# A two-layer decoder trunk: the first two projection blocks interleaved by contraction halves, decay logits shared by ScalarE and VectorE, the low-rank projection on column groups

**Trace summary.** The page is one execution under the profiler, slowest core; times in us unless marked ns, Lnnn a source line. Parts: engine busy times, 40 slices in busy tenths (PEclk is TensorE's granted clock), DMA queues, the critical chain, the costliest instruction groups (busy, mean ns, idle before and its releaser), DMA issues.

```text
span 686.4 us, 9712 instructions
## 1 busy us (share of the span) xinstructions
PE 646.6 (94%) x3594; PEld 535.0 (78%) x3594; DVE 470.6 (69%) x702; ACT 338.4 (49%) x562; POOL 30.3 (4%) x44
## 2 busy tenths in 40 slices
PE   4789999999999999999997999989999999999997
PEld 2457866677789988998885666667779998999885
DVE  2358999696787877787886846685678844555446
ACT  3244632544854345435427756665585445443440
POOL 0011010000000000000000000000000000000000
PEclk9889999999999999999999999999999999999999
DMA  8999778554598877878935677760349555565501
GB/s 305 380 377 352 244 265 309 198 176 154 181 317 311 296 250 270 317 258 287 343 118 183 221 270 246 259 230 1 123 145 336 193 185 187 184 182 198 195 32 61
DMA packets 61492, 156.87 MB, mean 229 GB/s; under 512 B 4124, under 2 KB 5000, under 8 KB 61464
## 3 DMA queue, kind: packets, MB, share of 16 engines
q1 hardware_dynamic: 50584, 114.56, 48.3%
q0 software_dynamic: 10880, 41.95, 17.5%
HBM read 155.44 MB, written 1.05 MB: 228 GB/s over the span
## 4 chain that ended last, share of the span: by engine, by line
PE 77%; DVE 12%; ACT 6%; DMA 2%; issue 2%; SPq 1%; ACTq 0%; DVEq 0%; POOLq 0%
PE ps L428 16%; PE ps L429 15%; PE ps L430 15%; PE ps L582 8%; PE ps L581 8%; PE ps L580 8%; DVE w_lo L1186 3%; ACT w_hi L860 2%; PE ps L488 2%; DVE ada_acc L1204 1%; DMA rows<-in_ada_b_dram 1%; DMA ada_raw<-in_ada_w_dram 1%; DVE a_lo L1329 1%; PE ps L512 1%; PE ps L496 1%
## 5 line engine op out<-in xcount | busy, mean ns | idle before, releaser
L1186 DVE TENSOR_TENSOR w_lo<-w_raw,w_hi 128x1024 fp32r<-128x1024 f32 x192 | 232.4, 1222 | 140.7 <-ACT w_hi L860 140.5
L860 ACT ACTIVATE w_hi<-w_raw 128x1024 fp32r<-128x1024 f32 x192 | 200.4, 1057 | 222.7 <-PE ps L430 116.8
L428 PE MATMUL ps<-w_hi,a_hi 128*128 128x512 f32 x288 | 121.1, 421 | 20.1 <-DVE a_lo L1329 14.1
L580 PE MATMUL ps<-a_hi,w_hi 128*128 128x256 f32 x448 | 126.9, 283 | 0.0
L582 PE MATMUL ps<-a_hi,w_lo 128*128 128x256 f32 x448 | 126.8, 283 | 0.0
L581 PE MATMUL ps<-a_lo,w_hi 128*128 128x256 f32 x448 | 126.8, 283 | 0.0
L429 PE MATMUL ps<-w_lo,a_hi 128*128 128x512 f32 x288 | 116.0, 403 | 0.0
L430 PE MATMUL ps<-w_hi,a_lo 128*128 128x512 f32 x288 | 115.5, 401 | 0.0
L428 PE MATMUL ps<-w_hi,m_hi 128*128 128x512 f32 x256 | 100.7, 393 | 0.0
L429 PE MATMUL ps<-w_lo,m_hi 128*128 128x512 f32 x256 | 100.4, 392 | 0.0
L430 PE MATMUL ps<-w_hi,m_lo 128*128 128x512 f32 x256 | 100.3, 392 | 0.0
(11 more groups left out here) (158 smaller groups left out, 509.1 us busy)
## 6 DMA issues: line engine op xcount, KB each, us to landing
w_raw<-in_mlp_w_dram SPq DMA_DIRECT2D x64, 1024.0 KB, 5.4
ada_raw<-in_ada_w_dram POOLq DMA_DIRECT2D x40, 1024.0 KB, 6.0
w_raw<-in_gla_w_in_dram SPq DMA_DIRECT2D x12, 1024.0 KB, 11.1
w_raw<-in_moba_w_in_dram SPq DMA_DIRECT2D x12, 1024.0 KB, 6.3
ada_raw<-in_ada_w_dram SPq DMA_DIRECT2D x4, 1024.0 KB, 10.8
arena<-in_ada_w_dram SPq DMA_DIRECT2D x4, 1024.0 KB, 12.8
w_raw<-in_gla_w_out_dram SPq DMA_DIRECT2D x4, 1024.0 KB, 7.7
w_raw<-in_moba_w_out_dram SPq DMA_DIRECT2D x4, 1024.0 KB, 5.1
```

What stands on the lines that cost most here:

```text
L428: mm(out, hi, w_hi[:, slot, wc], start=first, stop=False)
L580: mm(o, w_hi[:, u, w], a_hi[:, a, :], start=u == 0 and k == 0, stop=False)
L860: A(w_hi[:, c % SPLIT], w_raw[:, c // 2, c % 2], ACT.Copy).then_inc(hi_made, 1)
L1186: V.tensor_tensor(w_lo[:, c % SPLIT], w_raw[:, c // 2, c % 2], w_hi[:, c % SPLIT].bitcast(F32), ALU.subtract).then_inc(lo_made, 1)
```

**Starting point.**

| what | value |
|---|---|
| time, median of 3 runs | 689.35 us (689.27 to 690.94) |
| span of the profiled execution, first to last instruction | 686.4 us (the page gives no other time for this execution) |
| TensorE matmul busy | 646.6 us (94%) |
| VectorE busy | 470.6 us (69%) |
| ScalarE busy | 338.4 us (49%) |
| DMA | 156.87 MB, mean 229 GB/s |
| window 0 to 17 us: TensorE busy, DMA | 7.16 us, 304 GB/s |
| first projection matmul of layer 0 | starts at 27.84 us, after 3.80 us idle of TensorE |
| window 17 to 31 us: TensorE busy, granted clock, DMA | 9.38 us, 0.78, 387 GB/s |
| window 36 to 50 us: TensorE busy, granted clock, DMA | 11.04 us, 0.76, 383 GB/s |
| window 66 to 100 us: TensorE busy, VectorE busy, DMA | 34.00 us, 31.86 us, 259 GB/s |
| chain of waits over the span | TensorE 77%, VectorE 12%, ScalarE 6%, DMA 2% |

**Task.**

```python
c_act = jax.nn.silu(c)
for i in range(DEPTH):
    mod = (c_act @ ada_w[i] + ada_b[i])[:, None, :]
    sh1, sc1, g1, sh2, sc2, g2 = jnp.split(mod, 6, axis=-1)
    h = rms_norm(x, norm_mix_g[i]) * (1 + sc1) + sh1
    j = i // N_MIXERS
    if i % N_MIXERS == 0:
        y = gla_mixer(h, gla_w_in[j], gla_w_gate_up[j], gla_b_gate[j],
                      gla_onorm_g[j], gla_w_out[j])
    ...
    x = x + g1 * y
    h = rms_norm(x, norm_mlp_g[i]) * (1 + sc2) + sh2
    x = x + g2 * sq_relu_mlp(h, mlp_w1[i], mlp_w2[i])

def gla_mixer(h, w_in, w_gate_up, b_gate, onorm_g, w_out):
    ...
    q, k, v, r, glr = jnp.split(h @ w_in, splits, axis=-1)
    g = jax.nn.log_sigmoid((glr @ w_gate_up + b_gate).astype(f32)) / GLA_GATE_NORM
    G = jnp.cumsum(g.reshape(B, NC, L, H, DK), axis=2)
    q_dec = q * jnp.exp(G)
    k_inv = k * jnp.exp(-G)
    A = jnp.where(causal, jnp.einsum('bnihd,bnjhd->bnhij', q_dec, k_inv), 0.0)
    o_intra = jnp.einsum('bnhij,bnjhv->bnihv', A, v)
    k_tail = k * jnp.exp(G_last[:, :, None] - G)
    ...
    o = rms_norm(o, onorm_g).reshape(B, S, H * DV) * jax.nn.silu(r.astype(f32))
    return o.astype(h.dtype) @ w_out
```

**Change tried.** Blocks 0 and 1 (k and q) are projected in turns, the first contraction half of both, then the second half of both, with the second modulation rows and columns between the first halves. The low-rank projection puts its eight contraction pieces on four column groups of 32, with zero padded weights, and leaves the sum of the four groups to the next matmul, whose weights are held four times. ScalarE takes |z| of the logits out of PSUM itself while VectorE takes min(z, 0). The short vectors and the constants are loaded by GpSimd's program, and x ahead of the first conditioning block. GpSimd, not VectorE, clears `att` after the queries are scaled, ahead of its further conditioning loads. The slots of VectorE's accumulations (`adas`) are placed anew.

```diff
...
+    FIRST = [(0, 0), (0, 1), (1, 0), (1, 1), (0, 2), (0, 3), (1, 2), (1, 3)]
+    FIRST_DONE = [6, 8]
...
+        sel = sb("sel", [P, 1])
...
-        glr_w = sb("glr_w", [P, KC, RANK])
-        glr_up = sb("glr_up", [RANK, HDK])
-        glrT = sb("glrT", [RANK, SEQ])
+        glr_w = sb("glr_w", [P, KC, 32])
+        glr_up = sb("glr_up", [P, HDK])
+        glrT = sb("glrT", [P, SEQ])
...
+            def vec(at, n, src):
+                nc.gpsimd.dma_start(rows[at:at + n, :], src).then_inc(vec_in, 16)
+
+            vec(C_MIX, DEPTH * KC, mix_g.rearrange("l (k p) -> (l k) p", p=P))
+            vec(C_MLP, DEPTH * KC, mlp_g.rearrange("l (k p) -> (l k) p", p=P))
+            vec(C_BG, GH, gla_bg[0, :].rearrange("(k p) -> k p", p=P))
+            for l in range(DEPTH):
+                for s in range(2):
+                    vec(C_AB + (2 * l + s) * 2 * KC, 2 * KC,
+                        ada_b[l, 3 * s * D:(3 * s + 2) * D].rearrange("(k p) -> k p", p=P))
+
+            nc.gpsimd.memset(glr_w[:, :, :], 0.0).then_inc(pool_set, 1)
+            nc.gpsimd.memset(glr_up[:, :], 0.0).then_inc(pool_set, 1)
+            pool.wait_ge(pool_set, 2)
+            pool.wait_ge(ada_pe, 4)
+            with nc.allow_non_contiguous_dma(reason="sixteen columns"):
+                nc.gpsimd.dma_start(glr_w[:, :, 0:RANK],
+                                    gla_in[0, :, gla_in.shape[2] - RANK:].rearrange("(k p) n -> p k n", p=P)
+                                    ).then_inc(glr_in, 16)
+            for k in range(4):
+                nc.gpsimd.dma_start(glr_up[32 * k:32 * k + RANK, :], gla_up[0]).then_inc(glr_in, 16)
             for half in range(2):
                 pool.wait_ge(ada_pe, 6 + half + 1)
                 nc.gpsimd.dma_start(ada_raw[:, half], ada_part(4, half)).then_inc(ada_sw_in[half], 16)
+            nc.gpsimd.dma_start(restart.rearrange("p a b -> p (a b)"), restart_d.to_broadcast([P, GH * SEQ])
+                                ).then_inc(con_in, 16)
+            nc.gpsimd.dma_start(keep[:, :], keep_d).then_inc(con_in, 16)
+            nc.gpsimd.dma_start(onorm[:, :], gla_og.to_broadcast([P, DV])).then_inc(con_in, 16)
+            nc.gpsimd.dma_start(amask[:, :], amask_d).then_inc(con_in, 16)
+            for s in range(2):
+                nc.gpsimd.dma_start(gates[:, s], ada_b[0:1, (3 * s + 2) * D:(3 * s + 3) * D].to_broadcast([P, D])
+                                    ).then_inc(gb_in[0], 16)
+            pool.wait_ge(ada_pe, 8)
+            pool.wait_ge(qd_ok, 1)
+            nc.gpsimd.memset(att[:, :, :, :], 0.0).then_inc(zero_ok, 1)

             def load(l, n, half):
...
             sp.dma_start(eye[:, :], eye_d).then_inc(c_in, 16)
+            for tb in range(TB):
+                sp.dma_start(x[:, tb], x_d[0, tb * P:(tb + 1) * P, :]).then_inc(x_in[tb], 16)
             for half in range(2):
                 load_ada(0, half)
-            for tb in range(TB):
-                sp.dma_start(x[:, tb], x_d[0, tb * P:(tb + 1) * P, :]).then_inc(x_in, 16)
-
...
-            def constants():
-                with nc.allow_non_contiguous_dma(reason="sixteen columns"):
-                    sp.dma_start(glr_w[:, :, :],
-                                 gla_in[0, :, gla_in.shape[2] - RANK:].rearrange("(k p) n -> p k n", p=P)
-                                 ).then_inc(glr_in, 16)
-                sp.dma_start(glr_up[:, :], gla_up[0]).then_inc(glr_in, 16)
-                sp.dma_start(keep[:, :], keep_d).then_inc(con_in, 16)
-                sp.dma_start(amask[:, :], amask_d).then_inc(con_in, 16)
-                sp.dma_start(onorm[:, :], gla_og.to_broadcast([P, DV])).then_inc(con_in, 16)
-                sp.dma_start(restart.rearrange("p a b -> p (a b)"), restart_d.to_broadcast([P, GH * SEQ])
-                             ).then_inc(con_in, 16)
-                gate_biases(0)
+            load_pre(0, 2)
...
-                for n in range(MIX_BLOCKS):
+                order = [(n, d) for n in range(MIX_BLOCKS) for d in range(2)]
+                if l == 0:
+                    order[1:3] = [(1, 0), (0, 1)]
+                for i, (n, d) in enumerate(order):
                     w, c0 = (w_in, MIX_IN[l][n] * COLS) if n < 6 else (w_out, (n - 6) * COLS)
-                    if l == 0 and n == 0:
-                        load_pre(0, 2)
-                    for d in range(2):
-                        m = mix_base[l] // 2 + 2 * n + d
-                        load_piece(m, m % RAW, w[4 * d * P:4 * (d + 1) * P, c0:c0 + COLS])
-                        if l == 0 and n == 0 and d == 0:
-                            load_pre(1, 1)
-                            for half in range(2):
-                                load_ada(3, half)
-                    if l == 0 and n == 0:
-                        constants()
-                    if l == 1 and n == 1:
+                    m = mix_base[l] // 2 + i
+                    load_piece(m, m % RAW, w[4 * d * P:4 * (d + 1) * P, c0:c0 + COLS])
+                    if l == 0 and i == 0:
+                        load_pre(1, 1)
+                    if l == 0 and i == 1:
+                        for half in range(2):
+                            load_ada(3, half)
...
-                           ones[0:97, 0:1], start=True, stop=True)
+                           sel[0:97, :], start=True, stop=True)
...
             def first_norm():
+                for tb in range(TB):
+                    turn_norm(0, tb)
                 pe.wait_ge(c_ok, 1)
-                pe.wait_ge(set_up, 2)
+                pe.wait_ge(set_up, 3)
                 for half in range(2):
                     ada_rows(0, half, 6)
                 pe.wait_ge(vec_in, 16 * N_VEC)
                 tr(ps[:, 5, 0:N_ROWS], rows[0:N_ROWS, :], eye[0:N_ROWS, 0:N_ROWS]).then_inc(vec_T, 1)
+                ada_rows(2, 0, 7)
                 ada_cols(0, 4)
-                for tb in range(TB):
-                    turn_norm(0, tb)
-                for half in range(2):
-                    ada_rows(2, half, 7)
+                ada_rows(2, 1, 7)
                 pe.wait_ge(vec_ok, 1)
                 ada_cols(1, 5)
...
                 def glr():
-                    pe.wait_ge(glr_in, 32)
+                    pe.wait_ge(glr_in, 80)
                     for k in range(KC):
-                        z = mm(ps[0:RANK, 0, 0:SEQ], glr_w[:, k, :], hT[:, k, :], start=k == 0, stop=k == KC - 1)
+                        j = k % 4
+                        z = mm(ps[32 * j:32 * j + 32, 0, 0:SEQ], glr_w[:, k, :], hT[:, k, :], start=k < 4, stop=k >= 4)
                     z.then_inc(glr_p, 1)
...
-                    pe.wait_ge(z_ok, 1)
+                    pe.wait_ge(z_ok, GH)
+                    pe.wait_ge(za_ok, GH)
...
-                def second_mods():
-                    for i in range(2, 4):
-                        for half in range(2):
-                            ada_rows(ADA_FIRST[i], half, 4 + i)
-                    for i in range(2, 4):
-                        ada_cols(i, 4 + i)
-
-                sides = [{1: second_mods, 3: glr},
-                         {0: logits, 2: turn_k},
-                         {1: turn_q, 2: turn_tail, 3: scores},
-                         {2: lambda: update(0), 3: lambda: update(1)},
+                def second_rows(i):
+                    for half in range(2):
+                        ada_rows(ADA_FIRST[i], half, i - 2)
+
+                def second_cols(i):
+                    ada_cols(i, i - 2)
+
+                def first_blocks(sides):
+
+                    for s, (n, u) in enumerate(FIRST):
+                        pe.wait_ge(lo_made, mix_base[0] + s + 1)
+                        if n == 0:
+                            pe.wait_ge(a_ok, u + 1)
+                        if (n, u) == (0, 2):
+                            pe.wait_ge(mod_red, 4)
+                        for k in range(2):
+                            for tb in range(TB):
+                                z = three(ps[:, in_bank(n, tb), :], a_hi[:, 2 * u + k, tile(tb)],
+                                          a_lo[:, 2 * u + k, tile(tb)], s % SPLIT, slice(k * COLS, (k + 1) * COLS),
+                                          u == 0 and k == 0, u == 3 and k == 1)
+                            if (s, k) in sides:
+                                sides[s, k]()
+                        z.then_inc(unit_used, 1)
+                        if (s, 2) in sides:
+                            sides[s, 2]()
+
+                sides = [None, None,
+                         {0: turn_k, 1: turn_q, 3: turn_tail},
+                         {0: scores, 2: lambda: update(0), 3: lambda: update(1)},
                          {0: lambda: update(2), 1: lambda: update(3), 2: lambda: output(0), 3: lambda: output(1)},
                          {}]
                 pe.wait_ge(mod_red, 2)
-                for n in range(6):
-                    if n == 1:
-                        pe.wait_ge(mod_red, 4)
-                    if n >= 2:
```

(136 more changed lines are left out.)

**After the run.** Change in run time: +0.43%.

The changed kernel took 692.25 us, the median of 10 runs (690.0 to 694.27), against 689.58 us before in the same comparison: 0.43% slower by the ratio on record, 1.0043 with a 95% interval of 1.0025 to 1.0061. The two medians alone give 0.39%. One of the ten runs before took 922.47 us and is left out of the ratio. The spans of the two profiled executions lie further apart (692.3 and 686.4 us) than the medians, since the profiled execution of the changed kernel took 693.99 us, near the top of its runs; the medians decide, and the traces show where.

A forecast was written before the change was run, and what follows sets the result against it. TensorE and VectorE alternately pace the first 120 us. Queries about 8 us earlier, mostly given back (next accumulation 80.6 instead of 82), plus about 3 us from fewer accumulations: about 4 us faster, 685.5 us, range 680 to 690.

The forecast's parts named there:

- The stall itself: VectorE's next accumulation after the queries waits for GpSimd's memset (0.9 us or more), the load's issue and a landing of about 6 us.
- the scaled queries should be ready about 8 us earlier: On VectorE, scaled queries ready near 73 us instead of about 80.9, just ahead of the memset that waited for them.
- the 5.5 us: Interleaving the halves gives TensorE 24 more matmuls ahead of the second modulations, 24 x 0.23 = 5.5 us.
- the restart: TensorE's restart after the second modulation rows stays near 44 us, as weights and modulations share one DMA stream.
- the 2.6 us: TensorE's low-rank projection on four column groups takes about 1 us instead of 3.63 us, 2.6 us saved.
- the shared logits: Sharing the logits takes one pass off VectorE; no size given.
- The low-rank projection on column groups: On TensorE, four column groups should cost about 1 us, estimated from 16 matmuls of 512 columns in 1.90 us.
- Fewer accumulations before the states win back about 3 us more, in part spent later: On VectorE, fewer accumulations ahead of the states regain about 3 us, part of it spent later.
- The strongest other way: Crowded DMA delays weights, queries no earlier, 8 us stall uncovered, TensorE starves: 692 us; any slower outcome was given 0.13.

**Why the prediction was wrong.**

The prediction was 685.5 us, faster, with a range of 680 to 690; measured were 692.25 us, slower by 0.43%.

The main cause of the outcome is GpSimd's program order. The clearing of `att` was moved there, waits for the scaled queries, and stands ahead of the next two loads of the conditioning matrix, whose buffers VectorE had freed at 52.5 and 57.0 us. VectorE asks for the first of them right behind the queries and idles 7.87 us (queries done at 77.56 us, accumulation at 85.43 us), and TensorE then idles 5.78 us for a split weight. With these two loads issued ahead of the clearing and nothing else altered, the kernel took 684.33 us, 7.9 us less, ratio to the kernel before 0.9919 (0.9887 to 0.9951). The Trainium skill, page "PSUM — Partial Sum Buffer", section "Engine vs sequencer instructions", says that ScalarE's, VectorE's and GpSimd's queues are strictly first in, first out; the trace agrees, with 35.05 us in which GpSimd stood at the clearing and issued no load.

The prediction had counted this stall. It was wrong because it set a gain of 8 us against it, and the trace has 3.3 us. Point by point:

- *The stall itself* was foreseen with its mechanism and its size (clearing, issue and a landing of about 6 us): measured 0.95 us and, from issue to landing, 6.8 us, together with 7.87 us of idle time.
- *The step that failed: "the scaled queries should be ready about 8 us earlier"*, added up from 5.5 us for 24 matmuls done sooner and 2.6 us for the cheaper low-rank projection. They came 3.3 us earlier (77.56 instead of 80.86 us), and 2.6 to 5.6 us earlier in the four traces with this start and this amount of loads. So the stall ended 3.5 us later than the old start of that accumulation, not 1.4 us earlier.
- *Why the 5.5 us did not reach the queries.* The queries wait for the decays, and these for the logits, which end at 60.1 us, as before (60.2 us). Between the restart of the projections, behind the second modulations, and the logits stand the same 36 projection matmuls in both kernels. The 24 that are done sooner are of the block of q, of which the logits need nothing: 84 projection matmuls now lie ahead of the logits instead of 60.
- *Why the 2.6 us did not either.* The low-rank projection did fall from 3.63 to 1.07 us, but the restart, forecast to stay near 44 us, came at 46.12 instead of 43.82 us, and the 24 matmuls behind it took 0.3 us longer (both kernels begin them at 0.43 us apiece, eleven of them before and twelve now). What holds the restart is open: in a single execution that left out 2 MB of the loads, the second half's weights came 4.4 us sooner and the restart was at 45.88 us, but a wait of 1.45 us further up hides a part.
- *Where the 3.3 us came from.* They came behind the logits. The absolute value is taken by ScalarE beside VectorE, and ScalarE's logarithm ends at 64.05 instead of 65.72 us; VectorE takes it up 0.5 us later instead of 2.1, because in the kernel before the change a weight split, begun at 66.69 us, stood between. The subtraction that opens the cumulative sum starts at 64.56 instead of 67.84 us. The prediction had named the shared logits and put no number to them.
- *The low-rank projection on column groups* was forecast at about 1 us and took 1.07. The Trainium skill, page "TensorE: Matmul & The Clock Gate", section "Measured speedup vs the span model", gives 2.38 times for three tiles of 32 columns. No run here has three groups; four gave 3.63 / 1.07 = 3.4 times.
- *"Fewer accumulations before the states win back about 3 us more, in part spent later"* was right in sign and wrong in price. They won 4.1 us (from 3.5 us late to 0.6 us early at the first head's states), but two accumulations instead of one now stand between the second head's states and the third's, and the second of them makes the latter 2.3 us late. TensorE waits 2.28 us for them and, in this trace, does the outputs at a granted clock of 0.51, 7.81 us for the first pair instead of 4.72. With that one accumulation moved behind the fourth head's states, and the stall left in, the kernel took 687.93 us, 4.3 us less than the changed kernel and 1.5 us less than the kernel before (689.39 us there), so this is a second cause; with the two loads issued first as well it took 682.03 us, 10.2 us less than the changed kernel. The prediction had no term for the clock, and the half clock is no fixed part of the price: with 2 MB fewer to load TensorE waited 2.12 us at the same place and had the full clock.
- *The strongest other way* was named as 692 us, with the queries no earlier because crowded DMA delays the weights, the stall uncovered and TensorE starved. The time is that, the stall was largely uncovered and TensorE starved for 5.78 us. The reason is not shown: the queries did come earlier, and with the weights 4.4 us sooner the restart hardly moved. That the number fits to 0.3 us is in part luck.

The change without the stall takes 684.33 us, close to the 685.5 us that were forecast with the stall in. That is chance: the forecast counted the stall, and came near this time through a gain at the front that was too high.

**What to carry to other kernels.**

A small operation moved to an idle engine brings its wait along, and everything behind it in that engine's program inherits the wait; where the engine also issues loads, look which loads come next and who wants them first. When a stall is set against a gain, date both ends by the slowest input of the chain, here the logits, and count only the work that stood ahead of that input before. And a wait of TensorE can cost more than its length: in the changed kernel's trace 2.3 us of waiting went with another 3.1 us in the outputs behind it at half the clock, while in another trace a wait of 2.1 us at the same place went with none.

**What was not expected of the hardware.**

The same start, with the same program up to the queries, ran at two paces. In the window from 47 to 50 us, in the second contraction half, the changed kernel was granted half the clock and the kernel with one accumulation moved, far behind this window, the full one:

```profile
47.00:50.00 3.00, 3.00 (x8) 2.31 (x8) 2.75 (x4) 1.30 (x2) 0.00 (x0) 0.50 1.03 386
```

```profile
47.00:50.00 3.00, 3.00 (x15) 2.46 (x14) 2.74 (x4) 2.08 (x3) 0.00 (x0) 1.00 1.03 386
```

Half the clock is the 1.2 GHz level, 1.00 the 2.4 GHz level. In the first TensorE had idled 1.79 us between the two column products and 0.87 us ahead of the unit; in the second the 16 products ran without a gap and it idled 1.06 us ahead of the unit. The unit began at 46.12 and 46.23 us, and the queries ended at 77.56 and 75.25 us: 2.3 us by the pace alone, which is as large as some of the gains that are compared here. The other traces go the same way: with the two loads issued first, and with these and the accumulation moved, TensorE idled 0.99 and 1.24 us between the column products and was granted 0.50 and 0.60 in this window; with 2 MB fewer to load it had no gap there and was granted 1.00. At the outputs a single wait was not enough to tell: 2.28 and 2.26 us were followed by 0.51 and 0.50, and 2.12 us by 1.00. So a single trace of this kernel shows which waits are there, and what they cost is read from the medians.
